# SSD scan: decay spreads as tensor-by-scalar products on VectorE, with GpSimd keeping the scaled inputs

## The edit

The spreads of the decays become eight products of a 128x128 mask by one scalar per partition, on VectorE, counted on a semaphore of their own; the first is placed at the head of the chunk, the second right behind VectorE's product with `cb` of the first part. GpSimd keeps the scaled inputs, which it counts on a new semaphore.

```diff
--- before.py
+++ after.py
@@ -139,6 +139,7 @@
         self.rows_chains = self.tile + [Chain(self, f"tile_{t}_steps_done") for t in range(NT, ROWS)]
         self.units_split = self.half = 0
         self.ring, self.taps, self.roots = RING, 0, 0
+        self.inputs_scaled = [ctx.enter_context(nc.semaphore(f"scan_{n}_inputs_scaled")) for n in range(4)]
         self.decays_spread = [ctx.enter_context(nc.semaphore(f"decays_{n}_spread")) for n in range(4)]
         self.front_hi_staged = ctx.enter_context(nc.semaphore("front_rows_hi_staged"))
         self.front_lo_staged = ctx.enter_context(nc.semaphore("front_rows_lo_staged"))
@@ -4883,7 +4884,8 @@
 
         def __init__(self, d, q):
             n = 2 * d + q
-            self.chain, self.pooled, self.pools = c.scans[n], c.decays_spread[n], 0
+            self.chain, self.spread, self.spreads = c.scans[n], c.decays_spread[n], 0
+            self.scaled, self.scalings = c.inputs_scaled[n], 0
             self.first_bank, self.q, self.other, self.first_rows = 2 * n, q, None, None
             self.order = ((2, 3, 0, 1), (3, 2, 1, 0))[d]
             self.after, self.incl = ((c.after[:, 0, 0:P], c.upto[:, :]), (before, c.onward[:, :]))[d]
@@ -4913,28 +4915,23 @@
 
         def spread(part):
 
-            done = ch.steps
-
-            @ch.block.gpsimd
-            def _(p):
-                p.wait_ge(ch.steps_done, done)
-                heads = slice(g.heads.start + 8 * part, g.heads.start + 8 * part + 8)
-                p.tensor_tensor(g.seg_l, g.after.unsqueeze(1).broadcast_to([P, 8, P]),
-                                g.dta[:, tile, heads].unsqueeze(2).broadcast_to([P, 8, P]),
-                                ALU.mult).then_inc(g.pooled, 1)
-            g.pools += 1
-            return g.pools
+            @ch.block.vector
+            def _(v):
+                v.wait_ge(ch.steps_done, ch.steps)
+                for h in range(8):
+                    head = g.heads.start + 8 * part + h
+                    last = v.tensor_scalar(g.seg_l[:, h, :], g.after, g.dta[:, tile, head:head + 1], None, ALU.mult)
+                last.then_inc(g.spread, 1)
+            g.spreads += 1
 
         if main:
-            spread_made = spread(0)
-
             @ch.block.gpsimd
             def _(p):
                 p.wait_ge(ch.steps_done, start)
                 p.tensor_tensor(g.xdt, as_heads(xs[:, tile, g.columns]), over_width(g.dt[:, tile, g.heads]),
-                                ALU.mult).then_inc(g.pooled, 1)
-            g.pools += 1
-            xdt_made = g.pools
+                                ALU.mult).then_inc(g.scaled, 1)
+            g.scalings += 1
+            spread(0)
 
         @ch.block.tensor
         def _(pe):
@@ -4994,19 +4991,15 @@
             ch.steps += 1
             yield
             for part in range(2):
-                made = spread_made
-
                 @ch.block.tensor
                 def _(pe):
-                    pe.wait_ge(g.pooled, made)
+                    pe.wait_ge(g.spread, g.spreads)
                     pe.wait_ge(ch.steps_done, ch.steps)
                     for h in range(8):
                         last = pe.matmul(g.bank(h // 4)[:, h % 4 * P:(h % 4 + 1) * P], g.seg_l[:, h, :], g.incl,
                                          start=True, stop=True)
                     last.then_inc(ch.steps_done, 1)
                 ch.steps += 1
-                if part == 0:
-                    spread_made = spread(1)
                 yield
 
                 @ch.block.scalar
@@ -5023,11 +5016,13 @@
                     v.tensor_tensor(seg_g, seg_g, g.cb[:, 2 * part:2 * part + 2, :].unsqueeze(2).broadcast_to([P, 2, 4, P]),
                                     ALU.mult).then_inc(ch.steps_done, 1)
                 ch.steps += 1
+                if part == 0:
+                    spread(1)
                 yield
 
                 @ch.block.tensor
                 def _(pe):
-                    pe.wait_ge(g.pooled, xdt_made)
+                    pe.wait_ge(g.scaled, g.scalings)
                     pe.wait_ge(ch.steps_done, ch.steps)
                     for h in range(8):
                         last = pe.matmul(g.bank(0)[:, h * SSD_P:(h + 1) * SSD_P], g.seg_e[:, h, :],
```

## The computation

```python
def step(h, inp):
    xc, dtc, bc, cc = inp
    cs = jnp.cumsum(dtc * a, axis=1)
    seg = cs[:, :, None] - cs[:, None, :]
    lmat = jnp.exp(jnp.where(mask, seg, -jnp.inf))
    xdt = xc * dtc[..., None]
    cb = jnp.einsum('blgn,bsgn->blsg', cc, bc)
    y_diag = jnp.einsum('blsg,blsgh,bsghp->blghp', cb, lmat, xdt)
    y_off = jnp.einsum('blgn,bghpn->blghp', cc, h) * jnp.exp(cs)[..., None]
    h_new = (h * jnp.exp(cs[:, -1])[..., None, None]
             + jnp.einsum('bsgn,bsgh,bsghp->bghpn', bc, jnp.exp(cs[:, -1:] - cs), xdt))
    return h_new, y_diag + y_off
```

## The kernel as it stood

| | before |
|---|---|
| time, median of 3 runs | 3337.18 us |
| lowest, highest run | 3323.59, 3342.99 us |
| the profiled execution: its own time | 3322.91 us |
| the profiled execution: span | 3320.8 us |
| TensorE busy | 3105.4 us (94%) |
| VectorE busy | 2068.5 us (62%) |
| ScalarE busy | 1433.5 us (43%) |
| GpSimd busy | 266.2 us (8%) |
| mean granted TensorE clock | 0.967 |

### Profiler output for the unedited kernel

One profiled execution on the slowest core, in us unless ns is written; L12 is line 12 of the kernel. 1 busy time (PEld: TensorE's weight loads), 2 busy tenths in 40 slices (PEclk: granted clock), 3 DMA queues, 4 the chain that ended last, 5 costly groups with the idle time before them and its releaser, 6 DMA issues.

```text
span 3320.8 us, 53782 instructions
## 1 busy us (share of the span) xinstructions
PE 3105.4 (94%) x22240; PEld 2681.8 (81%) x22240; DVE 2068.5 (62%) x2935; ACT 1433.5 (43%) x2031; POOL 266.2 (8%) x327
## 2 busy tenths in 40 slices
PE   8999999898999999989999788989999989898998
PEld 8987887897998788789777677867888868787796
DVE  5876645688786664566755676855333366577555
ACT  5455544445545545454544433324222344413444
POOL 2100000000100000000100122211000001034000
PEclk9999999999999999999999889989999989988999
DMA  9965545696985564579663000003333233501554
GB/s 264 283 187 168 164 150 177 206 277 204 269 264 168 156 175 146 170 213 276 207 191 115 2 9 3 3 22 96 96 94 99 67 93 91 146 1 32 150 179 140
DMA packets 457725, 477.58 MB, mean 144 GB/s; under 512 B 18592, under 2 KB 348512, under 8 KB 457504
## 3 DMA queue, kind: packets, MB, share of 16 engines
q1 hardware_dynamic: 435968, 398.71, 40.5%
q0 software_dynamic: 21536, 75.72, 6.8%
HBM read 473.32 MB, written 1.05 MB: 143 GB/s over the span
## 4 chain that ended last, share of the span: by engine, by line
PE 74%; DVE 15%; ACT 5%; issue 4%; DMA 1%; POOL 0%; DVEq 0%; ACTq 0%; SPq 0%; POOLq 0%
PE banks L364 20%; PE banks L366 20%; PE banks L365 20%; DVE weights_lo L350 2%; ACT weights_hi L342 1%; PE banks L5033 1%; DMA raw_weights<-in_hy_w_in 1%; PE banks L1429 1%; DVE arena L4679 1%; PE banks L4187 1%; DVE third_weights_split L350 1%; DVE arena L1590 1%; DVE first_input_split L1448 1%; PE banks L5004 1%; PE banks L4327 1%
## 5 line engine op out<-in xcount | busy, mean ns | idle before, releaser
L350 DVE TENSOR_TENSOR weights_lo<-raw_weights,weights_hi 128x1024 fp32r<-128x1024 f32 (+3 forms) x436 | 514.1, 1181 | 379.6 <-ACT weights_hi L342 345.9
L342 ACT ACTIVATE weights_hi<-raw_weights 128x1024 fp32r<-128x1024 f32 (+3 forms) x436 | 445.2, 1024 | 569.0 <-PE banks L366 540.7
L315 DVE TENSOR_TENSOR weights_lo<-raw_weights,weights_hi 128x1024 fp32r<-128x1024 f32 x152 | 187.8, 1236 | 352.0 <-ACT weights_hi L308 168.7
L364 PE MATMUL banks<-first_input_split,weights_hi 128*128 128x256 f32 (+1 forms) x1204 | 343.9, 286 | 10.7 <-DVE first_input_split L1448 4.5
L366 PE MATMUL banks<-first_input_split,weights_lo 128*128 128x256 f32 (+1 forms) x1204 | 341.7, 284 | 0.0
L365 PE MATMUL banks<-first_input_split,weights_hi 128*128 128x256 f32 (+1 forms) x1204 | 339.6, 282 | 0.0
L308 ACT ACTIVATE weights_hi<-raw_weights 128x1024 fp32r<-128x1024 f32 x152 | 161.3, 1061 | 404.1 <-PE banks L366 395.5
L350 DVE TENSOR_TENSOR third_weights_split<-raw_weights,third_weights_split 128x1024 fp32r<-128x1024 f32 (+1 forms) x192 | 229.8, 1197 | 150.8 <-ACT third_weights_split L342 129.1
L342 ACT ACTIVATE third_weights_split<-raw_weights 128x1024 fp32r<-128x1024 f32 (+1 forms) x192 | 198.7, 1035 | 237.1 <-PE banks L366 226.4
L364 PE MATMUL banks<-work_split,weights_hi 128*128 128x512 f32 (+2 forms) x792 | 275.3, 348 | 9.4 <-DVE input_split L2770 5.5
L365 PE MATMUL banks<-input_split,weights_hi 128*128 128x512 f32 (+2 forms) x792 | 273.2, 345 | 0.0
(11 more groups left out here) (666 smaller groups left out, 7135.8 us busy)
## 6 DMA issues: line engine op xcount, KB each, us to landing
raw_weights<-in_w_ffn_gu SPq DMA_DIRECT2D x176, 512.0 KB, 5.5
raw_weights<-in_w_in SPq DMA_DIRECT2D x144, 512.0 KB, 3.7
raw_weights<-in_mlp_w SPq DMA_DIRECT2D x128, 512.0 KB, 3.9
arena<-in_ada_w POOLq DMA_DIRECT2D x96, 512.0 KB, 5.6
raw_weights<-in_w_ffn_down SPq DMA_DIRECT2D x80, 512.0 KB, 4.3
raw_weights<-in_w_branch SPq DMA_DIRECT2D x48, 512.0 KB, 3.5
raw_weights<-in_hy_w_in SPq DMA_DIRECT2D x48, 512.0 KB, 4.2
raw_weights<-in_ssd_w_in SPq DMA_DIRECT2D x48, 512.0 KB, 3.9
```

Of the source, the lines that this page charges most:

```text
L315: last = v.tensor_tensor(self.w_lo[:, u % 2, :], self.raw[:, u, :], self.w_hi[:, u % 2, :].bitcast(F32), ALU.subtract)
L342: last = s.activation(hi, raw, ACT.Copy)
L350: last = v.tensor_tensor(lo, raw, hi.bitcast(F32), ALU.subtract)
L364: pe.matmul(out, left_hi, right_hi, start=start, stop=False)
```

## Forecast, written ahead of the run

The prediction took TensorE to bound the whole run, but VectorE to end the waits first in the changed SSD scan. Its terms were summed to -8 to +4 us, likeliest -3 us, giving 3334 us, range 3321 to 3349 us.

## Timing with the edit

About level: a run takes 0.36% more time than it did.

The kernel became slightly slower: a median of 3341.92 us (3326.70 to 3362.45, 20 runs) against 3332.60 us before (3323.55 to 3348.71, 20 runs). The ratio is 1.0036 with a 95% interval of 1.0019 to 1.0052, which is 12 us with an interval of 6 to 17 us.

The account below looks back on a forecast made before the run.

Parts of the forecast that it names:

- What bounds the stage: SSD scan: VectorE ends the waits first, busy 27.03 of 30 us, then TensorE; no wait ends on the 16 old spreads.
- Time back from a GpSimd that is idle: VectorE's y additions and line 5023 products in the scan: about 17 us should come back; per phase -3 and -6 us.
- The price of a spread: Added 128x128 products on VectorE: four took 0.88 us, so eight take about 1.6 us and 16 spreads 26 us.
- The second spreads: Half of the added spreads, between VectorE's line 5023 products: +5 to +6 us per phase.
- The head: Chunk's head, before the masked products: four spreads cost 6.4 us, more beside GpSimd, VectorE idles there; +4 to +8 us per phase.
- GpSimd's stall: Chunk's head: spreads cost more beside GpSimd's scaled inputs; four 128x256 products took 3.32 us there instead of 1.14 us.
- The sum: Head, additions, products and second spreads over both phases of the scan: -8 to +4 us, likeliest -3 us.
- Some 4 us either way: End of the VectorE stretch in each phase of the scan: moves up to some 4 us either way.
- The way to the other side: Head spreads run at a third of their speed beside GpSimd, no backlog hides it; both phases lose 6 us: 3349 us.
- TensorE's backlog: Behind the VectorE stretch TensorE has a backlog until 2964 us that hides a few us of its shift.

## Afterwards

### Why the prediction was wrong

The forecast was 3334 us, some 3 us faster, with a scan between 8 us shorter and 4 us longer. The kernel became 12 us slower (6 to 17 us): 3341.92 us beside 3332.60 us. That the time still lies in the stated range, 3321 to 3349 us, and the change in the band of 0.5% that was held likeliest, is owed to their width; the way was the other one.

The main cause of the slower kernel is the four spreads (32 scalar products) that now stand on VectorE at the head of each output chunk, in front of the masked products that TensorE waits for. The scan is counted here from the state additions ahead of its first output chunk to the last y addition, in one profiled execution of each kernel. With these spreads alone on VectorE it took 133.5 us instead of 117.2 us; with the other half alone it took 111.0 us; with both 127.6 us. These 10.4 us agree with the 12 us that the runs showed.

- **What bounds the stage** was right: VectorE ends the waits first, and taking the spreads off GpSimd shortens no wait directly.
- **Time back from a GpSimd that is idle** was right in size. The y additions (with the products by the old state between them) fell from 24.8 to 19.4 us over both chunks, 2.7 us per chunk where 3 us were forecast. The products with the exponentials went from 2.9 to 1.22 us each.
- **The price of a spread** was right: 1.66 us for eight products, forecast 1.6 us from the first block's rows. The second spreads therefore a little more than fill what the faster products leave (20.98 us before, 22.61 us after, over both chunks).
- **The head was mis-sized, and that is the step that failed.** The head is the way from the state additions to the first product with the old state. The forecast was 4 to 8 us more per chunk: four spreads cost 6.4 us, less VectorE's idle time there, and more while GpSimd runs. Measured were 9.3 us in the first chunk and 11.1 us in the second. The spreads took 9.9 us, 3.7 us of which are GpSimd's stall, where the upper end left 1.6 us for it. VectorE's waits of before (2.4 us in the first chunk, 0.8 us in the second) are filled, as the low end had it. But TensorE's product with the old state waits for the masked products, which now stand behind the spreads, and so a new wait of 1.94 to 2.01 us comes at the other end, which the forecast put at nothing. TensorE is idle for 7.4 us, is granted a clock of 0.53 behind that, and takes 3.65 us for its first eight matmuls instead of 1.74 us.
- **The sum was wrong too.** The forecast's own terms per chunk (head +4 to +8 us, additions -3 us, products -6 us, second spreads +5 to +6 us) add up to 0 to +5 us, and over both chunks to 0 to +10 us. "Some 4 us either way" and a likeliest -3 us do not follow from them. Added up, they say slower; the measured 4.0 and 6.3 us per chunk lie at their upper end and beyond.
- **GpSimd's stall** was foreseen as a slowing: the 32 head products take 9.9 us beside the scaled inputs and 6.3 us when the inputs are held back until the spreads are done. Holding them took the scan from 127.6 to 120.9 us.
- **The way to the other side** that the forecast named, head products at a third of their speed and 6 us lost per chunk, is close to what came (4.0 and 6.3 us per chunk), though by another sum. Only the first three head products of a chunk met GpSimd, so that the first 16 took twice their time; the rest is the spreads' own length and the new wait.
- **TensorE's backlog** (matmuls still queued when VectorE is done) was to hide a few us. It hid nothing of the head's loss: with the head spreads alone on VectorE the head took 20.5 us more over both chunks, the additions 4.5 us less, and all behind them 0.2 us more. What the stretches behind the additions gave back, 4.7 us, came with the second spreads; with these alone on VectorE it was 5.7 us. One part is that the last of them runs on VectorE while TensorE works. The rest was not taken apart; the granted clock from the first of the last y additions on was 0.84 in the first chunk, and 0.77 before.

The price of the place shows by itself: with each spread right behind its scan's masked product the scan took 121.1 us, though VectorE did the same work. With the inputs held instead, 3.7 us above the kernel before remain: the head is still 13.1 us longer, nearly all of it the spreads' own 6.3 us per chunk, and the rest of the scan gave back 9.3 us.

The Trainium skill, on the page "SBUF — State Buffer" under "Who interferes with whom", says that VectorE and GpSimd share a pair of ports which one instruction holds until it ends, while the other blocks fully. Products by a scalar can be among those that want it, and so can additions with two inputs in SBUF when the GpSimd instruction reads SBUF. The trace agrees for the products: the longest of the 128x128 products took 1.94 us, where the usual one shows 0.28 us, and GpSimd's operations there take 1.9 us each. By that rule the forecast would have charged a head product that meets GpSimd up to one whole GpSimd operation, rather than a share of its speed.

### What to carry to other kernels

A gap in an engine's timeline is free room for more work only if no other engine waits for what stands behind it. Before work is put into one, see which instruction ends the gap and who waits for that instruction; work ahead of the instruction that the other engine waits for delays that engine, and here cost it its clock too (0.53 instead of 1.00); the same work behind it made the scan 6.4 us shorter. And when an operation moves off GpSimd to relieve VectorE, its place decides: here the second half of the same move, behind GpSimd's work, gained 6.2 us, and the first half, beside GpSimd and ahead of what TensorE waits for, lost 16.3 us.

### What the runs showed that was not expected

The part of the span up to the scan, with the same instructions in all six profiled kernels, took 2926.6 to 2953.2 us; this spread is larger than what the change moved. In the two kernels compared here, most of the 17.4 us goes with the granted clock in the second block's first mixer, which the change doesn't touch: these are the windows of 1750 to 2050 us, first of the kernel before and then of the kernel after.

```profile
1750.00:2050.00 300.00, 261.56 (x3707) 218.26 (x3705) 204.08 (x405) 123.40 (x266) 39.53 (x51) 0.92 0.11 31
```

```profile
1750.00:2050.00 300.00, 262.38 (x3392) 219.19 (x3392) 190.95 (x384) 115.84 (x255) 33.46 (x44) 0.86 0.10 29
```

In equal time TensorE got through 3707 instructions at 0.92 and 3392 at 0.86. Why the clock differs between executions was not tried. Over whole executions the mean granted clock was 0.962 with the change (20 runs) and 0.964 without it (17 runs of a later set), and within either kernel a clock lower by 0.001 goes with a time some 3 us longer. So the clock outside the scan may have a part in the measured 12 us; the scan's 10.4 us stand on the profiled executions alone. Who compares two profiled executions of this kernel has to cut out the stage that was changed, since the whole spans told 27.7 us here.
